# A transformer layer on eight cores: the order of the first loads, the adaLN slabs and the folding of the output projection

## What was changed

- The order of the first loads: the slabs and the w_in blocks alternate, and the gains, the sink logits and the rotary tables come behind them. Block 7 of w_in has a place of its own and doesn't wait for the cast of block 0. The loads of the b_mod rows (g1_bc, g2_bc) wait for the cast of block 7.
- TensorE makes the columns in two halves, and puts x's transposes between slabs 6 and 7. Slabs 8 to 11 run one per iteration in iterations 0 to 3, where two ran in each of iterations 0 and 1.
- Slabs 12 and 13 are folded in iterations 4 and 5, 14 and 15 in iteration 6; four of them were folded in iterations 2 to 5.
- The second half of a pair of transposed x tiles is evicted by ScalarE, not VectorE, for the first three pairs. The exp of the sink logits moves into iteration 2, and the small products of the gains behind the first evictions.
- In SyncE's iteration 6, slabs 16 and 17 are issued after the residual's load.

```diff
--- before.py
+++ after.py
@@ -322,7 +322,7 @@
     wf = [sb("vals", "wf0", [128, INC]), sb("keys", "wf1", [128, INC]), sb("keys", "wf2", [128, INC]), sb("wout", "wf3", [128, INC]),
           sb("xpath", "wf4", [128, INC]), sb("xpath", "wf5", [128, INC]),
           nc.alloc_sbuf_tensor_at("t_wf6", [128, INC], F32, offset=region["scores"][0] + RP * 2048)]
-    wf.append(wf[0])
+    wf.append(nc.alloc_sbuf_tensor_at("t_wf7", [128, INC], F32, offset=region["wout"][1]))
     again("vals", "keys", "wout")
     qd = sb("keys", "qd", [128, RQ, 8, 2, 128], BF16)
     kTb = sb("keys", "kTb", [128, RK, 4, 128], BF16)
@@ -403,7 +403,7 @@
 
         s_silz, s_srep, s_idb, s_gc, s_mod1, s_g1, s_eM, s_mod2 = (sem("s_silz"), sem("s_srep"), sem("s_idb"), sem("s_gc"),
                                                                   sem("s_mod1"), sem("s_g1"), sem("s_eM"), sem("s_mod2"))
-        s_fold, s_xn, s_eT, s_rope, s_raw, s_red, s_qk = (sem("s_fold"), sem("s_xn"), sem("s_eT"),
+        s_fold, s_xn, s_eT0, s_eT1, s_rope, s_raw, s_red, s_qk = (sem("s_fold"), sem("s_xn"), sem("s_eT0"), sem("s_eT1"),
                                                                      sem("s_rope"), sem("s_raw"), sem("s_red"), sem("s_qk"))
         s_eQX, s_eQY, s_mk, s_den, s_rcp, s_oA, s_oB = (sem("s_eQX"), sem("s_eQY"), sem("s_mk"), sem("s_den"), sem("s_rcp"),
                                                        sem("s_oA"), sem("s_oB"))
@@ -480,35 +480,36 @@
                 e.dma_start(out=xin[t % 2][:], in_=xs_d[t * 128:(t + 1) * 128, :]).then_inc(d_xin[t % 2], 16)
 
             def load_win(i):
-                if i == 7:
-                    sp.wait_ge(s_cast[0], 1)
                 e.dma_start(out=wf[i][:], in_=win_d[i * 128:(i + 1) * 128, :]).then_inc(d_wf[i], 16)
 
             e.dma_start(out=cTs[:], in_=cT_d).then_inc(d_cT, 16)
             load_slab(0)
-            load_win(0)
             load_slab(1)
             load_x(0)
             load_slab(2)
             e.dma_start(out=idf[:], in_=ident_d).then_inc(d_id, 16)
             e.dma_start(out=cols[:], in_=cols_d).then_inc(d_cols, 16)
+            load_win(0)
             load_x(1)
+            for q in range(3, 8):
+                load_slab(q)
+                load_win(q - 2)
+            load_win(6)
+            load_win(7)
             e.dma_start(out=gA[:].rearrange("p a b d -> p (a b d)"), in_=gainsA_d.partition_broadcast(128)).then_inc(d_gA, 16)
-            e.dma_start(out=gB[:], in_=gainsB_d).then_inc(d_gB, 16)
-            e.dma_start(out=esink[:], in_=sink_d.partition_broadcast(128)).then_inc(d_sink, 16)
-            load_win(1)
-            load_win(7)
             load_rope(0)
             load_rope(1)
-            for q in range(3, 8):
-                load_slab(q)
-                load_win(q - 1)
+            e.dma_start(out=gB[:], in_=gainsB_d).then_inc(d_gB, 16)
             load_x(2)
             load_x(3)
+            e.dma_start(out=esink[:], in_=sink_d.partition_broadcast(128)).then_inc(d_sink, 16)
+            load_slab(8)
+            load_slab(9)
+            load_slab(10)
+
+            sp.wait_ge(s_cast[7], 1)
             e.dma_start(out=g1_bc[:], in_=bmod_d[:, 2 * D:3 * D].partition_broadcast(128)).then_inc(d_g1, 16)
             e.dma_start(out=g2_bc[:], in_=bmod_d[:, 5 * D:6 * D].partition_broadcast(128)).then_inc(d_g2, 16)
-            for q in range(8, 11):
-                load_slab(q)
             for it in range(LAST):
                 m = it - LAG - 1
                 if NX <= it < NX + 3:
@@ -521,15 +522,15 @@
                     load_rope(it + 2)
                 if 0 <= it <= 4:
                     load_slab(11 + it)
-                if it == 6:
-                    load_slab(16)
-                    load_slab(17)
                 if 8 <= it < 18:
                     load_slab(it + 10)
                 if 0 <= m + 1 < NT:
                     if m >= 0:
                         store_x(m)
                     load_xres(m + 1)
+                if it == 6:
+                    load_slab(16)
+                    load_slab(17)
 
             load_xin(4)
             load_xin(5)
@@ -565,10 +566,9 @@
             e.dma_start(out=maskA[:], in_=maskA_d).then_inc(d_maskA, 16)
 
             pool.wait_ge(s_cast[0], 1)
-            pool.wait_ge(s_cast[1], 1)
-            pool.wait_ge(s_cast[7], 1)
             e.memset(vcaug[:], 1.0).then_inc(s_vone, 1)
             e.memset(vaug[:], 1.0).then_inc(s_vone, 1)
+            pool.wait_ge(s_cast[1], 1)
             pool.wait_ge(s_cast[2], 1)
             e.memset(qd[:], 0.0).then_inc(s_qz, 1)
 
@@ -674,15 +674,15 @@
                 mm.then_inc(s_slab, 1)
                 yield
 
-            def columns(rows, dst):
-
-                for b in range(16):
+            def columns(rows, dst, first):
+
+                for b in range(first, first + 8):
                     mm = e.matmul(dst[:, 2 * b:2 * b + 2], rows[:, b * 128:(b + 1) * 128], idf[:, 0:2], start=True, stop=True)
-                mm.then_inc(s_col, 1)
+                return mm
 
             def xn_transposes(p, h):
 
-                bank = bf(banks.take(pe, ("xnT", p, h), s_eT, 2 * p + h + 1))
+                bank = bf(banks.take(pe, ("xnT", p, h), (s_eT0, s_eT1)[h], p + 1))
                 pe.wait_ge(s_xn, 2 * p + 2)
                 pe.wait_ge(s_idb, 1)
                 for k in range(4):
@@ -695,7 +695,8 @@
                 width = 256 if c == 1 else 512
                 c0 = (0, 512, 768, 1280, 1792)[c]
                 bank = banks.take(pe, ("chunk", x, c), s_eC, c_count(x, c))
-                pe.wait_ge(s_eT, 2 * (x // 2) + 2)
+                pe.wait_ge(s_eT0, x // 2 + 1)
+                pe.wait_ge(s_eT1, x // 2 + 1)
                 for k in range(8):
                     pe.wait_ge(s_cast[k], 1)
                     mm = e.matmul(bank[:, 0:width], xnT[(x // 2) % 2][:, k, (x % 2) * 128:(x % 2 + 1) * 128],
@@ -782,7 +783,8 @@
                 if it == 16:
                     bank = banks.take(pe, ("columns",), s_mod2, 1)
                     pe.wait_ge(s_eM, 8)
-                    columns(stage[2], bank)
+                    columns(stage[2], bank, 0)
+                    columns(stage[2], bank, 8).then_inc(s_col, 1)
                     yield
                 if 0 <= m < NT:
                     merge_transposes(m)
@@ -842,13 +844,17 @@
                 mm.then_inc(s_PV, 1)
 
             pe.wait_ge(s_silz, 2)
-            for q in range(8):
+            for q in range(6):
                 slab(q, pss[q // 4], silz)
-            pe.wait_ge(s_row, 2)
+            pe.wait_ge(s_row, 1)
             pe.wait_ge(d_id, 16)
-            columns(rowb, po)
+            columns(rowb, po, 0)
+            slab(6, pss[1], silz)
             xn_transposes(0, 0)
             xn_transposes(0, 1)
+            slab(7, pss[1], silz)
+            pe.wait_ge(s_row, 2)
+            columns(rowb, po, 8).then_inc(s_col, 1)
             for it in range(LAST):
                 n = it - LAG
                 if n == 0:
@@ -868,11 +874,10 @@
                             values(G)
                     for _ in between(it):
                         pass
-                    if it < 2:
+                    if it < 4:
                         pe.wait_ge(s_srep, 1)
-                        for q in (8 + 2 * it, 9 + 2 * it):
-                            pe.wait_ge(s_row, 1)
-                            slab(q, pss[0], srep)
+                        pe.wait_ge(s_row, 1)
+                        slab(8 + it, pss[0], srep)
 
             for s in range(3):
                 for G in VALUES.get((NT, s), ()):
@@ -976,6 +981,19 @@
                 act.wait_ge(s_eC, c_count(x, c))
                 e.activation(sq[:, c0:c0 + w], raw[:, c0:c0 + w], AF.Square, scale=HD ** -0.5).then_inc(s_sq, 1)
 
+            def take_xnT(p):
+
+                src = banks6[TURN["xnT", p, 1]]
+                w = 1 if p == 0 else 0
+                act.wait_ge(s_T, 2 * p + 2)
+                act.wait_ge(s_mod1, 3)
+                if p == 2:
+                    act.wait_ge(s_C, c_count(1, 4))
+                for i in range(4):
+                    ac = e.activation(xnT[p % 2][:, 4 + i, :], bf(src)[:, i * 256:(i + 1) * 256], AF.Identity,
+                                      bias=sh1c[:, 4 + i, w:w + 1], scale=gw1c[:, 4 + i, w:w + 1])
+                ac.then_inc(s_eT1, 1)
+
             def o_square_a(n):
                 act.wait_ge(s_oA, n + 1)
                 act.wait_ge(s_ln2, n + LAG)
@@ -1055,6 +1073,11 @@
                 if nb > 4:
                     bias_exp(_version(n), 4)
                 yield
+                if it == 2:
+                    act.wait_ge(d_sink, 16)
+                    e.activation(esink[:], esink[:], AF.Exp).then_inc(s_esink, 1)
+                if it in (1, 3):
+                    take_xnT((it + 1) // 2)
                 if 3 <= it < 5:
                     bias_exp(0, 2 * (it - 3))
                     bias_exp(0, 2 * (it - 3) + 1)
```

(52 more changed lines are left out.)

## The computation

```python
# S = 4096 latent tokens, 256 context tokens, D = 1024, 8 + 8 heads of 64
mod = (silu(c) @ w_mod + b_mod)            # w_mod is 1024 x 6144
mod_c = (silu(c_ctx) @ w_mod + b_mod)
sh1, sc1, g1, sh2, sc2, g2 = split(mod, 6)
h  = rms_norm(x, norm1_g) * (1 + sc1) + sh1
hc = rms_norm(ctx, norm1_g) * (1 + csc1) + csh1
q_a, k_a, v_a, q_b, k_b, v_b = in_proj(h, w_in)      # w_in is 1024 x 2304
# the same projection for hc; QK norm; axial rotary positions for q_a, k_a
o_a = window_attention(q_a, k_a, v_a, k_ctx, v_ctx, sink)
o_b = neighbourhood_attention(q_b, k_b, v_b, k_ctx, v_ctx, rpb)
x = x + g1 * (concat(rms_norm(o_a, on_a), rms_norm(o_b, on_b)) @ w_out)
h2 = rms_norm(x, norm2_g) * (1 + sc2) + sh2
x = x + g2 * ((silu(h2 @ w_gate) * (h2 @ w_up)) @ w_down)
```

## Where the time went without the edit

| what | value |
|---|---|
| time, median of 3 runs | 1979.66 us (1977.59 to 1981.86) |
| profiled execution, its own time | 1978.38 us |
| its span on the slowest core | 1976.8 us |
| PE busy | 1765.4 us (89%) |
| DVE busy | 936.6 us (47%) |
| ACT busy | 793.0 us (40%) |
| HBM read and written | 156.21 MB and 33.55 MB |

### Profiler output for the unedited kernel

The page is one execution under the profiler, slowest core; times in us unless marked ns, Lnnn a source line. Parts: engine busy times, 40 slices in busy tenths (PEclk is TensorE's granted clock), DMA queues, the critical chain, the costliest instruction groups (busy, mean ns, idle before and its releaser), DMA issues.

```text
span 1976.8 us, 32836 instructions; the slowest of 8 cores (1952.7 to 1976.8 us)
## 1 busy us (share of the span) xinstructions
PE 1765.4 (89%) x11644; PEld 950.1 (48%) x11846; DVE 936.6 (47%) x1703; ACT 793.0 (40%) x1344; POOL 68.4 (3%) x81
## 2 busy tenths in 40 slices
PE   3777798898988888888769999999999999999998
PEld 1334465566555555555444444444444444444443
DVE  1257666676576677777753333232333333333222
ACT  1235767775767778777762101010110101011010
POOL 1200100000000000000110000000000000000000
PEclk8888999998998999999979999999999999999999
DMA  8752523222134111111979030201103021120201
GB/s 249 261 142 69 123 100 101 89 88 100 66 89 99 68 68 68 60 44 44 181 152 224 10 117 12 97 32 64 65 1 118 11 89 40 54 75 1 85 1 65
DMA packets 70687, 169.03 MB, mean 86 GB/s; under 512 B 5504, under 2 KB 34816, under 8 KB 69504
## 3 DMA queue, kind: packets, MB, share of 16 engines
q1 hardware_dynamic: 51968, 144.04, 21.1%
q0 software_dynamic: 18560, 22.87, 7.7%
HBM read 156.21 MB, written 33.55 MB: 96 GB/s over the span
## 4 chain that ended last, share of the span: by engine, by line
PE 66%; ACT 10%; issue 9%; DVE 8%; DMA 5%; SPq 1%; ACTq 0%; DVEq 0%
PE p_po L912 15%; PE p_pss L894 15%; PE p_pss L889 15%; ACT t_P L1099 5%; PE p_fb L736 5%; PE p_fb L701 4%; PE p_pss L820 3%; PE p_fb L671 3%; DMA t_stage<-w_mod 3%; PE p_po L840 2%; DMA t_xin<-xs_scratch 1%; ACT t_raw L975 1%; DVE t_qk_bf L1174 1%; PE p_pss L816 1%; PE p_pss L660 1%
## 5 line engine op out<-in xcount | busy, mean ns | idle before, releaser
L1099 ACT ACTIVATE t_P<-p_pss 128x1024 bf16<-128x1024 f32 x378 | 381.0, 1017 | 165.7 <-PE p_pss L820 112.9
L1114 ACT ACTIVATE t_sg<-p_pss 128x512 f32<-128x512 f32 x176 | 105.1, 597 | 780.4 <-PE p_pss L889 765.0
L894 PE MATMUL p_pss<-t_xn2T,t_wu 128*128 128x512 bf16 x1379 | 331.6, 380 | 5.8 <-DVE t_actT L1440 4.2
L889 PE MATMUL p_pss<-t_xn2T,t_wg 128*128 128x512 bf16 x1376 | 329.6, 379 | 1.7
L1440 DVE TENSOR_TENSOR t_actT<-p_pss,t_sg 128x512 bf16<-128x512 f32 x176 | 121.8, 692 | 410.2 <-PE p_pss L894 403.6
L912 PE MATMUL p_po<-t_wd,t_actT 128*128 128x512 bf16 x1381 | 303.8, 379 | 1.4
L701 PE MATMUL p_fb<-t_w_in_bf,t_xnT 128*128 128x512 bf16 (+1 forms) x1091 | 249.6, 362 | 29.6 <-DVE t_kTb L1197 20.9
L894 PEld LDWEIGHTS p_pss<-t_xn2T,t_wu 128*128 128x128 bf16 x1408 | 138.0, 98 | 171.5 <-issue 6.4
L912 PEld LDWEIGHTS p_po<-t_wd,t_actT 128*128 128x128 bf16 x1408 | 137.7, 98 | 166.2
L889 PEld LDWEIGHTS p_pss<-t_xn2T,t_wg 128*128 128x128 bf16 x1408 | 136.5, 98 | 159.0
L701 PEld LDWEIGHTS p_fb<-t_w_in_bf,t_xnT 128*128 128x128 bf16 x1168 | 106.7, 99 | 116.8 <-issue 38.5
(11 more groups left out here) (146 smaller groups left out, 1693.9 us busy)
## 6 DMA issues: line engine op xcount, KB each, us to landing
t_stage<-w_mod SPq DMA_DIRECT2D x24, 1024.0 KB, 11.2
t_xt<-x SPq DMA_DIRECT2D x32, 512.0 KB, 4.6
t_xres<-x SPq DMA_DIRECT2D x32, 512.0 KB, 3.4
xs_scratch<-t_xres SPq DMA_DIRECT2D x32, 512.0 KB, 3.1
t_xin<-xs_scratch SPq DMA_DIRECT2D x32, 512.0 KB, 4.4
t_xrs<-xs_scratch SPq DMA_DIRECT2D x32, 512.0 KB, 3.6
out<-t_xrs SPq DMA_DIRECT2D x32, 512.0 KB, 2.6
t_wf<-w_in SPq DMA_DIRECT2D x8, 1152.0 KB, 17.2
```

The costliest lines, as they stand in the source:

```text
L889: mm = e.matmul(pg[J % 2], wg[g][:, k, jj * 128:(jj + 1) * 128], xn2T[blk % 2][:, k, :], start=(k == 0), stop=(k == 7))
L894: mm = e.matmul(pu[J % 2], wu[g][:, k, jj * 128:(jj + 1) * 128], xn2T[blk % 2][:, k, :], start=(k == 0), stop=(k == 7))
L1099: e.activation(P[:, G % RP, :], pss[G % 2][:], AF.Exp).then_inc(s_P, 1)
L1114: e.activation(sg[:], pg[J % 2], AF.Silu).then_inc(s_sg, 1)
```

## A guess before measuring

The head start of the loads was taken to bound the kernel where the change acts, up to 83 us a chain of DMA landings and matmuls. 21 + 12 + 3 - 3 = 33 us gave 1947 us, range 1932 to 1963.

## On the chip

Faster: a run takes 1.2% less time than it did.

| | before | after |
|---|---|---|
| time, median | 1980.76 us | 1955.31 us |
| span of the slowest core in the profiled execution | 1976.8 us | 1953.5 us |
| spans of the eight cores | 1952.7 to 1976.8 us | 1938.7 to 1953.5 us |

The ratio is 0.9875, with a 95% interval of 0.9852 to 0.9897; against 1979.66 us that is 24.7 us less. The ratios, and the differences in us that are worked out from them, leave out executions in which the cores of one die ran longer at a lower granted clock, while the medians count all executions.

A forecast was written before the change was run, and what follows sets the result against it.

The forecast's parts named there:

- step 5: First attention iteration: four fold instructions cost VectorE 5 us where it is already busy, perhaps 3 us lost on the path.
- Step 1: Front: the load queue stands behind block 0's cast, that behind the sink; this gap of about 6 us of traffic goes.
- Step 2: End of the front: the first projection, at 87 us before, should start at 65 to 67 us, 21 us gained.
- Step 3: Iterations 0 and 1: most of a 15.6 us slab wait goes with one slab per iteration, 12 us gained.
- Step 4: Iterations 2 to 5, limited by VectorE: fewer folds and x evictions there, but two slabs enter TensorE; 3 us gained.
- The way to the other side: Start of attention: late folds and moved slabs hold up VectorE and load queue, early loads wait; about 1985 us, slower 0.03.

## Review

### Why the prediction was right on the whole, and where its steps missed

The prediction was 1947 us with a range of 1932 to 1963; measured were 1955.31 us. The direction and the range held. It summed to 33 us; 22.8 us are found behind attention's first two iterations, and 24.7 in the total.

**The main cause.** Three parts make the gain, all ahead of attention, and no single one is most of it. The largest is the order of the loads. With the new load order alone (with block 7's own place and the casts that follow the order) the kernel was 11.7 us faster than before by the ratio of 0.9941, and VectorE's scaling of tile 0 came at 86.1 us instead of 95.8. The second is one slab of w_mod per iteration in place of two. On top of the new order, one slab per iteration and the later folds gave 8.9 us by the ratios, and the two iterations between the scalings of tiles 0 and 2 took 23.0 us instead of 31.3. The folds' move is worth nothing in the total (step 5). Going the other way, the changed kernel with two slabs per iteration again took 1960.5 us, 5.2 us more in a single execution, with 30.6 us instead of 23.9 between the same marks. The third part is the split columns with the transposes between the slabs and the shared evictions: without them 4.2 us of the gain are gone by the ratios, and from the start of slab 7 to the first projection it is 15.9 us instead of 11.4. The three make up the 24.7 us, but only their rough sizes are known: the interval of the first is 1.8 to 21.8 us, and the intervals of the two ratios behind the third overlap (0.9877 to 0.9916 and 0.9852 to 0.9897).

**Step 1, the queue's wait for the cast behind the sink loses 6 us of traffic: wrong as the main cause.** The wait was there, and taking only it away gave 314 GB/s instead of 216 from 20 to 40 us. The whole was 4.4 us faster at best guess (ratio 0.9978, interval 0.9954 to 1.0002), and the first projection 2.7 us earlier, no more than two jobs differ by. Slab 7 did come 4.2 us earlier, but ran slower (5.6 us instead of 3.67 in the median of the cores), and part of the advance was lost again. With the sink's load and exp put back in front, the changed kernel lost nothing (ratio 0.9858). The 12.4 us of sink in the chain of waits were the path by which one load was issued late, not time that the end waited for: all of it together was worth 4.4 us at best guess. What counted more was which bytes went ahead of the slabs; the new order was not tried with the queue's wait left in, so its 11.7 us include what the wait costs. A slab's load is issued when the slab three places before it has been multiplied, so each w_in block ahead of one slab delays the next round too. Slab 3 came to TensorE at 43.9 us before, 38.4 with the wait alone gone, and 28.4 with the new order; slab 7 at 73.6, 67.0 and 60.9. These are the slowest cores; in the median of the cores slab 7 came at 72.4, 68.2 and 61.4. The three rows of slab 7, of before, of the wait gone and of the order alone:

```profile
73.58 3.67 PE L660 MATMUL p_pss<-t_stage,t_silz 128*128 128x512 f32 x8 [1.42 <-DMA t_stage<-w_mod]
```

```profile
67.00 6.18 PE L659 MATMUL p_pss<-t_stage,t_silz 128*128 128x512 f32 x8 [4.96 <-DMA t_stage<-w_mod]
```

```profile
60.86 6.25 PE L660 MATMUL p_pss<-t_stage,t_silz 128*128 128x512 f32 x8 [5.60 <-DMA t_stage<-w_mod]
```

The Trainium skill says in "DMA: Bandwidth & Descriptors", section "Queues, rings and completion order", that each DMA engine takes the descriptors of a ring in order; by that rule a block issued first holds back the slab behind it. The traces agree: with the wait gone slab 3 was issued at 19.16 us and came to TensorE 19.2 us later, behind three w_in blocks; with the new order it was issued at 15.95 us and came 12.5 us later, behind one.

**Step 2, the first projection 21 us earlier: too large, 17.** It started at 69.8 us instead of 87.1 in the median of the cores, 17.3 us earlier; 65 to 67 had been forecast. The estimate had slab 7 at 50 us and all of w_in at 62. On the slowest core they came at 59.9 and 69.7 us. It counted 19 MB ahead of the end of w_in; in the first 70 us the DMA engines moved 21.01 MB, since x, rotary tables and gains, issued right behind the last block from 45 us on, share the transfers with it.

**Step 3, 12 us in iterations 0 and 1 from a slab wait of 15.6 us: too large, and for the wrong reason.** Between the scalings of tiles 0 and 2 7.3 us were won (31.2 to 23.9). The 15.56 us in the chain before were the time from the load's issue to its landing. TensorE's own timeline has 3.35 us of idle time there, on the slowest core:

```profile
103.50 1.67 PE L701 MATMUL p_pss<-t_w_in_bf,t_xnT 128*128 128x512 bf16 x7
...
105.91 3.65 PE L660 MATMUL p_pss<-t_stage,t_srep 128*128 128x512 f32 x8
112.91 6.61 PE L660 MATMUL p_pss<-t_stage,t_srep 128*128 128x512 f32 x8 [3.35 <-DMA t_stage<-w_mod]
```

The slab behind this wait took 6.61 us instead of 3.65, so the wait cost that core 3.35 + 2.96 = 6.3 us, and it needed 37.7 us from tile 0 to 2. But five of the eight cores did not wait at all and needed 31.2. With the load order alone no core waited for a slab there, the slowest was busy in 20.00 of 20 us, and the distance was 31.3 us, as on the five cores before. The gain that all cores share is TensorE's slab work, two slabs in 6.9 us, moved out of iterations that it fills. A part of it is lost on three cores of the changed kernel, which wait 2.9 to 3.5 us for slab 8 (25.8, 25.8 and 27.3 us from tile 0 to 2).

**Step 4, 3 us in the iterations before attention: right.** From tile 2 to 5 the distance fell from 48.5 to 44.9 us, 3.6.

**Step 5, 3 us lost to the folds in the first attention iteration: right in kind, somewhat small.** That iteration grew from 18.3 to 22.1 us. With all four slabs folded in the two iterations before it, it took 17.8 us, and the three iterations from tile 2 to 5 grew from 44.9 to 49.7; the kernel took 1956.53 us, the same as the changed one. VectorE bounds both sides, so the late folding brings nothing. The next iteration is 1.5 us longer than before, 34.4 against 32.9, but the cores differ by 2 to 3 us there (31.8 to 33.8 before, 33.3 to 35.9 after), and no run explains it.

**The way to the other side,** early loads that wait at attention while the time grows, did not come. What had been gained by the end of the second attention iteration, 22.8 us, was there at the end.

What stays open: how the 4.2 us of the third part divide between the split columns, the transposes and ScalarE's evictions, since they were only undone together; how much of the first part is order and how much the queue's wait; and the issue of slabs 16 and 17 behind the residual's load, which was not tried alone.

### What to carry to other kernels

A DMA piece in the chain of waits runs from issue to landing; look at the idle time of the engine that waits for it (3.35 us here, under a piece of 15.56, and on five of eight cores none) before counting it as gain, and at more cores than the slowest. While transfers are at full rate, filling a gap in the queue helps only as far as the bytes that the next step needs come first; here the new order, with the gap filled, gave 9.7 us at the first tile, and the gap alone 2.4, which is within what two jobs differ by. Work moved between engines or iterations pays where it leaves the engine that bounds its stretch (slabs out of TensorE's iterations, 6.7 us between tiles 0 and 2 and about 5 in the total), and not where both places have the same bound (folds, 0).

### What the runs showed of the hardware that was not expected

TensorE's clock in the serial part of the front cost up to 5 us, and it differed from core to core. On the slowest core of the kernel with the load order alone, TensorE waited 5.60 us for slab 7, and the stretches of slab 7 and of the columns ran near half clock:

```profile
52.00:61.00 9.00, 3.40 (x9) 1.31 (x8) 0.00 (x0) 2.11 (x1) 0.00 (x0) 0.90 0.98 308
61.00:67.00 6.00, 6.00 (x8) 2.20 (x8) 1.36 (x1) 0.00 (x0) 0.00 (x0) 0.58 0.88 258
68.00:75.00 7.00, 6.54 (x39) 6.57 (x40) 0.26 (x2) 3.38 (x4) 0.00 (x0) 0.60 0.99 327
```

Slab 7 took 6.25 us and the 32 small matmuls of the columns 6.05 us there; on other cores the same work took as little as 3.67 and 3.70 us. A clock near 0.6 means that most of the stretch was at 1.2 GHz, the lower of the two levels, and 1.00 that all of it was at 2.4 GHz. The Trainium skill describes in "TensorE: Matmul & The Clock Gate", section "HAM oscillation — how this bites in real kernels", how waits for DMA between groups of matmuls bring the clock down again each time. The rows above agree, with 5.60 us of waiting ahead of a slab at 0.58.

Matmuls put into the wait did not prevent it in every case. Core 4 of the changed kernel was busy in 6.35 of the 8 us from 52 to 60, at a clock of 1.00, and then waited 4.00 us for slab 7:

```profile
52.00:60.00 8.00, 6.35 (x41) 4.09 (x39) 0.00 (x0) 2.11 (x1) 0.00 (x0) 1.00 0.98 332
62.00:69.00 7.00, 6.06 (x8) 2.37 (x8) 1.36 (x1) 0.49 (x1) 0.00 (x0) 0.63 0.68 250
```

Slab 7 took 6.06 us on that core, against 3.67 on the slowest one, which had waited 1.21 us. How fast slab 7 ran went, by and large, with the wait right before it: in the changed kernel it took 3.67 us behind waits of 0.41 to 2.76 us, and 5.37, 6.70 and 6.06 us behind waits of 2.41, 3.12 and 4.00 us.
